# One of two experts' weight transfers issued by GpSimd instead of SyncE

## What was changed

In experts 6 to 27 SyncE issues the transfers of the even experts only. GpSimd gets a loop of its own that issues those of the odd experts on its own queue, with the same waits on `chunk_used`, the same sizes, places and semaphores. Experts 0 to 5 and 28 to 31 stay with SyncE.

```diff
@@ SyncE
-                def load_big_pair(m):
-                    for half in range(2):
-                        for n in range(NB):
-                            e = 2 * m + half
-                            sp.wait_ge(chunk_used, (e + first - 2) * NT + RUN * n + RUN)
-                            sp.dma_start(big_place_of(half, n), expert_big_part(e, n)).then_inc(big_in[half][n], 16)
+                def load_big_even(m):
+                    for n in range(NB):
+                        e = 2 * m
+                        sp.wait_ge(chunk_used, (e + first - 2) * NT + RUN * n + RUN)
+                        sp.dma_start(big_place_of(0, n), expert_big_part(e, n)).then_inc(big_in[0][n], 16)
...
                 with sp.Fori(3, NE // 2 - 2) as m:
-                    load_big_pair(m)
+                    load_big_even(m)
                 load_pair(NE // 2 - 2)
                 load_last_pair()
@@ GpSimd
+            def one_pass(c, first, most_tokens=None):
+                def load_big_odd(m):
+                    for n in range(NB):
+                        e = 2 * m + 1
+                        gp.wait_ge(chunk_used, (e + first - 2) * NT + RUN * n + RUN)
+                        gp.dma_start(big_place_of(1, n), expert_big_part(e, n)).then_inc(big_in[1][n], 16)
+
+                if most_tokens:
+                    most_tokens()
+                with gp.Fori(3, NE // 2 - 2) as m:
+                    load_big_odd(m)
+            passes(gp, one_pass)
```

## The computation

```python
D_MODEL = 1024; SEQ = 256; N_EXPERTS = 32; D_EXPERT = 1024      # all float32
def moe(h, w_router, b_router, w_moe_in, b_moe_in, w_moe_out, b_moe_out):
    ...                                                          # gates: softmax over the 4 best experts of a token
    for e in range(N_EXPERTS):
        z = hf @ w_moe_in[e] + b_moe_in[e]                       # 1024 x 2048 weights
        zg = jnp.minimum(z[:, ::2], SWIGLU_LIMIT)
        zl = jnp.clip(z[:, 1::2], -SWIGLU_LIMIT, SWIGLU_LIMIT)
        act = zg * jax.nn.sigmoid(SWIGLU_ALPHA * zg) * (zl + 1.0)
        out = out + gates[:, e:e + 1] * (act @ w_moe_out[e] + b_moe_out[e])   # 1024 x 1024 weights
```

## The kernel as it stood

| | before |
|---|---|
| time, median of 3 | 1124.45 us (1124.18 to 1124.82) |
| the profiled execution: its time, its span | 1123.92 us, 1121.9 us |
| TensorE matmul busy | 1096.8 us (98%) |
| VectorE, ScalarE, GpSimd busy | 348.1, 174.4, 0.7 us |
| DMA queue of SyncE, share of 16 engines over the span | 92.4% |
| bytes moved, mean rate | 437.29 MB, 390 GB/s |
| chain that ended last | PE 78%, DMA 17%, DVE 4% |

### Its profile

How to read it: one execution, slowest core, us unless ns; L and a number is a source line. 1 busy time by engine, 2 the same in 40 slices (tenths; PEclk the granted TensorE clock), 3 DMA queues, 4 the chain that set the end, 5 groups by cost and what they waited for, 6 DMA issues and landing times.

```text
span 1121.9 us, 13705 instructions
## 1 busy us (share of the span) xinstructions
PE 1096.8 (98%) x5558; PEld 477.8 (43%) x5558; DVE 348.1 (31%) x896; ACT 174.4 (16%) x427; POOL 0.7 (0%) x8
## 2 busy tenths in 40 slices
PE   9999999999999999999999999999999999999996
PEld 7978888633333333333333333333333333333332
DVE  7999973222111111111111111122222111112112
ACT  6311451400110000000000000001000000001002
POOL 0000000000000000000000000000000000000000
PEclk9999999999999999999999999999999999999999
DMA  8554677899999999999999999999999999999996
GB/s 345 188 198 169 259 271 284 322 371 425 426 426 433 431 432 432 432 430 432 432 436 430 430 431 432 432 432 430 432 433 435 430 430 432 431 425 427 428 426 268
DMA packets 26528, 437.29 MB, mean 390 GB/s; under 512 B 3200, under 2 KB 3456, under 8 KB 6144
## 3 DMA queue, kind: packets, MB, share of 16 engines
q1 hardware_dynamic: 26064, 436.05, 92.4%
q10 hardware_dynamic: 432, 0.79, 0.2%
HBM read 434.99 MB, written 1.05 MB: 389 GB/s over the span
## 4 chain that ended last, share of the span: by engine, by line
PE 78%; DMA 17%; DVE 4%; issue 1%; ACT 0%; SPq 0%; DVEq 0%; ACTq 0%
PE ps L1572 33%; DMA mem<-in_w_moe 16%; PE ps L1614 15%; PE ps L1221 12%; PE ps L1535 5%; PE ps L1586 3%; PE ps L1464 2%; PE ps L1594 2%; PE ps L1526 1%; PE ps L1422 1%; DVE late L717 1%; DVE late L1156 1%; DVE late L1153 1%; DVE late L1154 1%; PE ps L1270 1%
## 5 line engine op out<-in xcount | busy, mean ns | idle before, releaser
L1572 PE MATMUL ps<-mem,late 128*64 128x512 f32 x2048 | 459.7, 596 | 8.4 <-DMA mem<-in_w_moe 8.4
L1572 PEld LDWEIGHTS ps<-mem,late 128*64 128x64 f32 x2048 | 141.3, 137 | 295.7 <-issue 287.1
L1153 DVE TENSOR_SCALAR late<-ps 128x256 f32<-128x256 f32 x64 | 27.2, 425 | 653.9 <-PE ps L1572 653.9
L1614 PE MATMUL ps<-mem,late 128*64 128x512 f32 x1024 | 227.4, 595 | 0.4 <-DMA mem<-in_w_moe 0.4
L1221 PE MATMUL ps<-mem 128*128 128x256 f32 (+1 forms) x640 | 135.9, 371 | 0.5 <-DMA mem<-in_w_mix 0.5
L1614 PEld LDWEIGHTS ps<-mem,late 128*64 128x64 f32 x1024 | 70.8, 137 | 133.9 <-issue 132.4
L1221 PEld LDWEIGHTS ps<-mem 128*128 128x128 f32 x640 | 117.0, 190 | 17.5 <-issue 3.9
L1535 PE MATMUL ps<-late 64*128 64x512 f32 x256 | 63.6, 615 | 0.8 <-ACT late L681 0.8
L669 ACT ACTIVATE late<-late 128x256 f32<-128x256 f32 x32 | 13.3, 417 | 323.2 <-DVE late L1153 323.2
L717 DVE TENSOR_TENSOR mem<-mem 128x1024 f32<-128x1024 f32 (+11 forms) x111 | 59.2, 576 | 7.9 <-ACT mem L533 6.3
L1518 PE MATMUL ps<-xs,late 128*64 128x512 f32 x256 | 60.4, 592 | 0.2 <-DVE late L717 0.2
(11 more groups left out here) (167 smaller groups left out, 521.2 us busy)
## 6 DMA issues: line engine op xcount, KB each, us to landing
mem<-in_w_moe SPq DMA_DIRECT2D x66, 4096.0 KB, 33.6
mem<-in_w_moe SPq DMA_DIRECT2D x51, 2048.0 KB, 14.2
mem<-in_w_mix SPq DMA_DIRECT2D x26, 1024.0 KB, 4.9
mem<-in_w_moe SPq DMA_DIRECT2D x16, 1024.0 KB, 10.1
mem<-in_w_moe SPq DMA_DIRECT2D x4, 512.0 KB, 20.5
out<-xs SPq DMA_DIRECT2D x2, 512.0 KB, 3.3
mem<-in_x_t ACTq DMA_DIRECT2D x3, 256.0 KB, 4.8
mem<-mem SPq DMA_DIRECT2D x12, 64.0 KB, 2.9
```

What stands on the lines that cost most here:

```text
L1153: ve.tensor_scalar(gate_z[:, cols], z[:, 0], LIMIT, None, ALU.min).then_inc(gate_ok, 1)
L1572: i = pe.matmul(ps[64 * n:64 * n + SLOTS, half, :], h_sel[:, k % 4, k // 4, :], w[:, 512 * n:512 * n + 512], start=(k == 0 and half == 0), ...
L1614: i = pe.matmul(ps[64 * q:64 * q + SLOTS, 2, :], act_tile(k), w[:, 512 * q:512 * q + 512], start=(k == 0), stop=(k == KF - 1))
```

## On the chip

The edit cost 0.81% of the run time.

With the change the kernel takes 1133.32 us (median of 4 runs, 1132.30 to 1133.85), before 1124.32 us: 9.0 us more, a ratio of 1.0081 with a 95% interval of 1.0069 to 1.0093.

A forecast was written before the change was run, and what follows sets the result against it. The prediction took the DMA transfers, with engines full at 433 GB/s, to bound the kernel where the change acts. Its sum was 1124.45 + 14.5 - 2.5, about 1136 us, 8 times in 10 between 1122 and 1151.

The forecast's parts named there:

- the transfers set the pace, and a second queue adds nothing: Where the change acts: DMA engines full at 433 GB/s, an expert's transfers 29.1 us against TensorE's 27.4; issuing sooner brings nothing.
- two queues share about evenly: While both queues have work: each gets about half of the engines, an assumption that no run had shown yet.
- as forecast for a third that shares: A 4 MB third needed now takes up to 19.4 us, while one for the next expert lands beside it.
- TensorE enters the last four experts some 14 us late: At the start of the last four experts: TensorE some 14 us later than in the kernel before.
- the 14.5 of the sum: When TensorE waits: about 1.5 thirds of later experts, 14.5 us of transfers, have landed that don't help yet.
- the waits begin earlier: TensorE's waits for weights begin earlier than in the kernel before, whose first wait was put at about 866 us.
- TensorE wins back only about 2 us in the last four experts: In the last four experts, where SyncE alone loads: TensorE wins back only about 2 us, 2.5 in the sum.
- the loss could vanish if the engines served the queues in the order of issue: Both queues served nearly in order of issue: nothing moves, end at 1124.5 us; chance of within 0.2% was 0.20.
- A cost for each transfer: Rival in the follow-up runs: GpSimd's software queue costs 0.27 us for each of 33 transfers, 9 us; no chance given.
- the theory of order: Follow-up runs: two queues with work share the engines, so next-expert thirds land beside the third that TensorE waits for.

## Review

### Why the prediction was right in direction and range, and where its sum was off

The prediction was 1136 us, from 1122 to 1151, slower with a chance of 0.70; 1133.3 us was measured.

**The main cause.** Two queues share the DMA engines about evenly, so weights land out of the order in which TensorE needs them. With the change, TensorE's last wait ends with the last third (4 MB of weights) of expert 25 at 949.7 us; the kernel before began that third at 934.3 us. When that third begins, 8.0 MB of the next two experts have already moved, in the kernel before 1.4 MB, and the difference takes 15.4 us at 431 GB/s: the lag. TensorE never gets all of these 15.4 us back. The runs show that this is order and not the issuer. With the odd experts on ScalarE's hardware queue the kernel takes 1133.5 us, the same; with GpSimd and SyncE taking turns by thirds, so that neighbours in the order of use lie on different queues, 1124.8 us, the time before.

**That the transfers set the pace, and a second queue adds nothing: right.** The rate from 500 to 700 us is 431 GB/s after and 432 before, at a DMA share of 1.00 in both. The Trainium skill (DMA: Bandwidth & Descriptors, Issuing engines are not separate DMA queues) says that all issuers' transfers run on the same 16 engines and interleave, and that a second issuer saves only issue time; the trace agrees on the rate, and here the interleaving cost 9 us.

**That two queues share about evenly: right, and it was an assumption.** From 500 to 700 us GpSimd's queue has 51.5% of the engines and SyncE's 48.7%. Where GpSimd took only experts 23, 25 and 27, the thirds of expert 22 landed 19.4 us apart, as forecast for a third that shares. The Trainium skill (DMA: Bandwidth & Descriptors, Queues, rings and completion order) has each engine go round the queues with work packet by packet; the even shares and the 19.4 us agree with it, and no run here shows the single packets in turn.

**That TensorE enters the last four experts some 14 us late, since about 1.5 thirds of later experts have landed that don't help yet: right in size.** At the last wait it was 1.6 thirds more than before, and the lag 15.4 us; at the beginning of expert 28 it was 14.6 us (1014.09 against 999.49 us). That 14.6 is so near to the 14.5 of the sum is in part luck. In between, the kernel before waited 3.0 us for experts 26 and 27, and the kernel after lost 2.6 us that the prediction didn't have: after its last wait TensorE's matmuls of that third took 9.71 us instead of 7.09, at a lower clock. The two nearly cancel.

**That the waits begin earlier: right, with a misreading beside it.** They begin at 658 us in TensorE's timeline, against 884.5 us. The prediction had the kernel before first wait at about 866 us; but what begins there in the chain that ended last, at 866.75 us, is a transfer, which TensorE waits for at 913.7 us.

**That TensorE wins back only about 2 us in the last four experts (2.5 in the sum): too small.** This is the term that was mis-sized, and the prediction gave no row for it. The lag fell there from 14.6 us to 10.1 us of span, so 4.5 us were won back. The kernel before still waits five times in these experts, 3.8 us by its idle times (0.41, 1.04, 0.87, 1.04 and 0.43), and the kernel after not once. The idle times are short of the 4.5 us since the ends of matmuls are modelled: where nothing is waited for, the next matmul begins somewhat before the modelled end of those in front (at 986.67 us after ones from 979.75 us that are modelled 7.09 us long, in the kernel after). The rest of the way from 1136 to 1133.3 us is that the two profiled executions are 10.1 us apart and the medians 9.0.

**That the loss could vanish if the engines served the queues in the order of issue** was the way to the other side. It isn't what they do, but taking turns by thirds gets a like effect, 1124.8 us.

**How a lead hides it.** A lead is weights that have landed before TensorE needs them. With GpSimd issuing only experts 7 to 13, where TensorE still had its lead, the kernel took 1124.3 us, unchanged; issuing only experts 23 to 27, where the lead was almost used up, 1141.8 us. A cost for each transfer would give 3.3 us for the first (12 of 33 transfers) and 2.5 us for the second (9 of 33): the cost goes with the place, not with the number. For the second, 1135 to 1140 us had been expected on the theory of order, so its loss too was put too low: all three thirds of expert 23 had landed when expert 22 was complete, and TensorE got expert 22's last third 25.5 us later than in the kernel before.

**Waiting or a lower clock?** Counted on TensorE alone, the change adds only 3.8 us of waits for transfers (12.6 against 8.8 us), and three thirds whose matmuls took 8.56, 9.98 and 9.71 us instead of 7.09 add 7.0. But a slow third before the last wait only shortens a later wait, since the transfers set when that ends. With the odd experts on ScalarE's queue the clock fell in part at other thirds, and those at 716.87 and 833.45 us took the usual 7.09 us; yet the waits end at 716.87, 833.45 and 950.00 us, where with GpSimd they end at 716.49, 833.10 and 949.70. In the ScalarE run a third of 7.09 us at 716.87 us was followed by a wait of 3.37 us, and one of 8.78 us at 775.17 us, 1.7 us longer, by a wait of 1.66. So of the 7.0 us only the 2.6 behind the last wait remain in the time. This is read from traces: no run took the lower clock away.

### What to carry to other kernels

When the DMA engines are already full from one queue, as here, a second queue brings no bandwidth but can give up the order: split so that whatever lies on the two queues side by side is needed side by side, or keep one queue. Look for the lead of the consumer before pricing a change in loading: where there is one, and the order is restored before it is used up, a change of order costs nothing; at the end of a stream, where there is none, it costs most. A DMA share of 100% doesn't say that the bytes that land are those that someone waits for.

### What the runs showed of the hardware that was not expected

TensorE's clock fell after waits of a few microseconds. In the kernel after, the three last thirds (4 MB of weights, 32 matmuls) that followed idle times of 3.06 to 3.11 us took 8.56 to 9.98 us instead of 7.09, and the 60 us windows that hold them have a mean granted clock of 0.94 to 0.97. Where GpSimd took only experts 23 to 27, the 20 us windows with waits of 6.5 to 7.3 us stand as low as 0.78. The columns are time, busy us and instructions of PE, PEld, DVE, ACT and POOL, TensorE's granted clock, DMA share, GB/s:

```profile
800.00:820.00 20.00, 20.00 (x96) 6.37 (x94) 3.39 (x11) 1.81 (x4) 0.94 (x2) 1.00 1.01 436
820.00:840.00 20.00, 12.90 (x54) 4.29 (x52) 2.14 (x6) 1.53 (x3) 0.77 (x2) 0.78 1.00 429
840.00:860.00 20.00, 13.49 (x54) 3.85 (x52) 2.50 (x8) 0.42 (x1) 0.00 (x0) 0.79 1.01 435
...
880.00:900.00 20.00, 20.00 (x96) 6.58 (x94) 2.50 (x8) 1.40 (x3) 0.53 (x1) 1.00 1.02 438
```

The first of these waits ends at 836.06 us; from 837 to 842 us the mean is 0.54, so for most of that stretch the lower of the two levels, 1.2 GHz, was granted:

```profile
837.00:842.00 5.00, 5.00 (x16) 1.39 (x12) 0.00 (x0) 0.00 (x0) 0.00 (x0) 0.54 0.97 419
```

The length of one wait doesn't settle it: with the odd experts on ScalarE's queue a wait of 3.37 us at 716.87 us left the third at 7.09 us, and one of 1.66 us at 950.00 us was followed by 8.78 us.

Of the software queue itself nothing was seen that costs. From 500 to 700 us its 4 MB transfers land in 37.4 us where those of SyncE's hardware queue beside them take 37.1. Over all 33 of each it is 34.6 against 30.9 us, but ScalarE's hardware queue in its place has 34.3 against 29.5: the difference goes with the odd experts, not with the kind of queue.
